# Two-layer GLA and mixture-of-experts kernel: modulation columns turned one place later, a fourteenth weight piece, and the output gate's products behind the routing

## The chip, the cores and the metric

The kernel runs on one core of one Trainium2 chip. The metric is device time in microseconds of one execution; the change is judged by the median of several executions of each kernel on the same chip.

## The reference, cut to what matters

Two layers work on 256 latent tokens and 256 context tokens of width 1024, all in fp32. Each layer takes a modulation of 6 x 1024 numbers for each stream, `silu(c) @ w_mod[i] + b_mod[i]`; layer 0 has a dense SwiGLU, layer 1 the choice of 2 of 8 experts.

```python
sh1, sc1, gt1, sh2, sc2, gt2 = jnp.split((silu_c @ w_mod[i] + b_mod[i])[:, None, :], 6, axis=-1)
p = split_proj(modulate(rmsnorm(x, g_mix_pre[i]), sh1, sc1) @ w_in[i])
...
x = x + gt1 * rmsnorm(y_x, g_mix_post[i])
x = x + gt2 * rmsnorm(ffn(modulate(rmsnorm(x, g_ffn_pre[i]), sh2, sc2)), g_ffn_post[i])
```

## The kernel before, in words

**Layout.** Tokens run along the columns: `xT`, `hT` and `mixT` hold 8 tiles of 128 features by 512 tokens (context first). Layer 1 has no context after its scan, so its later parts work on 256 columns. Five engines run instruction streams written by hand and meet at semaphores. PSUM has 8 banks `ps[0]` to `ps[7]`. The list `plan()` (L211 to L322) names every PSUM tile in TensorE's order, with its bank: `rot()` deals banks 0 to 3 in turn, other tiles have fixed ones. `begin` (L812) makes TensorE wait until every earlier tile of that bank has been read out (`drained`), and TensorE takes its stream in order, so all that follows waits too:

```python
def begin(name, ahead=0):
    ...
        pe.wait_ge(drained[bank_of[name]], nth_of[name])
```

**Modulation.** `w_mod` comes in 24 chunks of 2 MB, (layer, 0 to 11). For each chunk TensorE makes a row tile `mrow` (`mod_rows`, L870: 16 products of 512 columns), ScalarE copies it to the one row buffer `mrow` in SBUF (`take_rows`, L1658; before it overwrites the buffer it waits until the chunk before has been turned), TensorE turns that buffer into columns (`mod_cols`, L882: waits for the copy, then 4 transposes into a tile `mcol`), and VectorE adds groups, bias and gain into `modv` (`take_mods`, L2094; its first instruction, L2104, reads the bank out). Chunks are dealt to places between the other work (`MODS`, L59): "keys", "added" and "states" around the scan of layer 0, "outputs" ahead of the output projection, "residual" behind it, "entry" ahead of the dense SwiGLU, "second" behind it; "entry1", "keys1", "states1" and "last" in layer 1. `mods` (L889) at a place issues row tiles and, one behind, column tiles, and ends with the columns of its own last chunk.

**The place "outputs".** It has chunks (0, 10), (0, 11) and (1, 0), and banks 4, 5, 6, 7 dealt in turn (L295). In TensorE's stream it stands between the sums of squares of the four heads (`oss`, L1107) and the output projection `y` (L1111 to L1129: for each of 8 tiles 24 products of 512 columns, the first three tiles' halves on the short-conv rows first). VectorE meanwhile works through `head(0)` to `head(3)` (L2305) with splits of the first three `y` weight tiles between, and calls `take_mods(*MODS["outputs"])` behind `head(3)` (L2333).

**Layer 1's end.** Behind `y` of layer 1 come the sum of squares `yss`, the place "last" (chunks (1, 10) and (1, 11), both turned), the squares of the new residual (`ssq`, L1132), and on VectorE `add_branch`, `take_mods`, eight products of the identity with the output gate (`gate_diag`, L2352) and `normalise`. ScalarE modulates; TensorE makes the gate's rows (`gate`, L1179), the router's logits (`lg`), the token rows (`ht`) and the counts (`pos`). VectorE chooses experts and writes one-hot rows (`select`, L2436), TensorE gathers tokens (L1212), and the experts begin.

**Experts.** Each expert's weights are 42 pieces of 1 MB (`ORDER`, L107). Piece n goes into slot n mod `ESLOTS`: twelve slots in `ring`, the thirteenth in `mixT` (`piece_words`, L667). SyncE issues the pieces in order (L765 to L785); a slot's first piece waits for what the slot held, later ones for the release of the piece `ESLOTS` before (`wait_free`). Piece 0 waits for the last `y` tile of layer 1. The program holds three forms of an expert: over 128 tokens (`big`), 65 to 128 (`mid`, weights split into high and low parts by ScalarE L1858 and VectorE L1974, TensorE L1364, L1366 and L1372) and up to 64 (`few`, TensorE L1272 and L1312). The inputs here take `mid` and `few` in turn, then `few`.

Of the kernel before, what the change touches and what calls it, by code (L numbers as in the profile page):

```python
# [61 lines left out]
        "states1": ((1, 9),), "last": ((1, 10), (1, 11))}  # L62

# [27 lines left out]
ESLOTS = RINGW // PIECE + 1  # L91
# [119 lines left out]
def plan():  # L211
# [11 lines left out]
    def mods(place, banks=None):  # L223

        at = [0]

        def nxt():
            at[0] += 1
            return rot() if banks is None else banks[(at[0] - 1) % len(banks)]

        chunks = MODS[place]
        for n, ch in enumerate(chunks):
            use(("mrow", *ch), nxt(), ("mod", *ch))
            if n:
                use(("mcol", *chunks[n - 1]), nxt())
        use(("mcol", *chunks[-1]), nxt())
# [12 lines left out]
    for L in range(DEPTH):  # L249
# [69 lines left out]
    use(("pos",), 7)  # L319
    for i in range(4):  # L320
        use(("out", i), (0, 1, 4, 5)[i])
# [3 lines left out]
def hybrid_backbone(nc, x, c, ctx_in, c_ctx, w_mod, b_mod, g_mix_pre, g_mix_post, w_in, w_decay, b_decay, gla_norm,  # L325
# [35 lines left out]
    with ExitStack() as stack:  # L361
# [18 lines left out]
        with nc.sbuf_tensor("below_rounded", [P, JF * TOK], F32):  # L380
            with nc.sbuf_tensor("work_rounded", [P, 14336 - JF * TOK], F32R) as work_r:
                pass
        work = sb("work", [P, 14336])
# [68 lines left out]
        yslot = part(5120, 2, D)  # L452
# [9 lines left out]
        slotno = part(13312, 256)  # L462
        before = part(13568, P)
        tie = part(13696, NE * NE)
        rank_words = part(13760, 2, TT, NE * NE)
# [261 lines left out]
        def _(sp):  # L727
# [32 lines left out]
            for e in range(NE):  # L760
# [48 lines left out]
        def _(pe):  # L809
# [150 lines left out]
            for L in range(DEPTH):  # L960
# [118 lines left out]
                for pairs in ((0,), (1,)) if L == 0 else ((0, 1),):  # L1079
                    heads = [2 * r + p for r in pairs for p in range(2)]  # L1080
                    accs = {h: begin(("o", L, h), 2 * L + i) for i, h in enumerate(heads)}
# [49 lines left out]
                mods("residual" if L == 0 else "last")  # L1131
                square_sum(("ssq", 2 * L + 1), KD, n)  # L1132
                if L == 0:
# [41 lines left out]
            pe.wait_ge(gate_diag_ready, 1)  # L1175
            for i in range(2):
                acc = begin(("gate", i))
                for j in range(4):
                    ins = pe.matmul(acc[:, j * P:(j + 1) * P], ones[:], gate_diag[:, 4 * i + j, :], start=True,  # L1179
                                    stop=True)  # L1180
                end(ins)

# [24 lines left out]
            for b in range(8):  # L1207

                pe.wait_ge(drained[b], max(nth_of[n] for n in tile_at if bank_of[n] == b and tile_at[n] < at[0]) + 1)
            pe.wait_ge(route_ready, 1)  # L1210
# [131 lines left out]
            def few_end(e):  # L1342

                H = FEW
                add_slots(e, lambda s, half: yslot[H * half:H * half + H, 0, 0:512],
                          lambda s, half: swt_up[H:2 * H, :] if half else swt[0:H, e % 2, :], 1)
                last_gather(e)
# [97 lines left out]
            def mid_end(e):  # L1445

                add_slots(e, lambda s, half: yslot[:, 0, half * 512:(half + 1) * 512],
# [4 lines left out]
            def big(e):  # L1452
# [79 lines left out]
                add_slots(e, lambda s, half: yslot[:, s, half * 512:(half + 1) * 512],  # L1532
# [6 lines left out]
            gather(0, 1)  # L1539
            outs_at = at[0]  # L1540
# [16 lines left out]
        def _(act):  # L1557
# [123 lines left out]
            for L in range(DEPTH):  # L1681
# [102 lines left out]
                take_rows(*MODS["residual" if L == 0 else "last"])  # L1784
                for k in range(KD):
                    act.wait_ge(res_ready, 2 * L * KD + k + 1)
                    square(xT[:, k, c0:], n)
                inverse_rms(("ssq", 2 * L + 1), n, D)
# [20 lines left out]
            for i in range(2):  # L1809
                wait_tile(act, ("gate", i))  # L1810
                drains(act.copy(gate_rows[:, 4 * i:4 * i + 4, :],
                                bank(("gate", i))[:].rearrange("p (k n) -> p k n", k=4)), ("gate", i))
            act.wait_ge(logits_in, 2)
            act.activation(small[:, 4:6, :], small[:, 2:4, :], ACT.Exp).then_inc(ex_ready, 1)
            for i in range(4):
                wait_tile(act, ("ht", i))
                drains(act.copy(htok[:, i // 2, (i % 2) * 512:(i % 2 + 1) * 512], bank(("ht", i))[:]), ("ht", i))
            act.wait_ge(route_ready, 1)
# [22 lines left out]
            def few_end(e):  # L1841

                act.wait_ge(y_ready, STEPS * (e + 1))
                act.copy(yslot[0:FEW, 0, 0:512], ps[0][0:FEW, :]).then_inc(y_scalar, STEPS)

            def mid(e):
# [37 lines left out]
                act.copy(yslot[:, 0, 0:512], ps[0][:]).then_inc(y_scalar, STEPS)  # L1884
# [38 lines left out]
        def _(dve):  # L1923
# [210 lines left out]
            for L in range(DEPTH):  # L2134
# [3 lines left out]
                if L:  # L2138
                    normalise(2 * L, 0, (x_low, in_high), (("qk", 1, 3),))
                    split_in(("v", 1, 0), ("v", 1, 1))  # L2140
                    take_mods(*MODS["entry1"])
# [118 lines left out]
                take_mods(*MODS["keys1" if L else "keys"])  # L2260
                conv(3)
                if L == 0:
                    take_mods(*MODS["added"])
# [37 lines left out]
                take_mods(*MODS["states1" if L else "states"])  # L2301
# [30 lines left out]
                if L == 0:  # L2332
                    take_mods(*MODS["outputs"])  # L2333
# [20 lines left out]
                normalise(2 * L + 1, c0, None if L else (x_low, x_high))  # L2354
                if L == 0:
                    take_mods(*MODS["entry"])
# [20 lines left out]
                    take_mods(*MODS["second"])  # L2377
# [71 lines left out]
            def arrange():  # L2449
# [4 lines left out]
                words = yslot[:, 0, 0:7 * R * R].rearrange("p (k a b) -> p k a b", k=7, a=R)  # L2454
# [82 lines left out]
            def few_end(e):  # L2537
# [3 lines left out]
                dve.tensor_copy(yslot[H:2 * H, 0, 0:512], ps[0][H:2 * H, :]).then_inc(y_vector, STEPS)  # L2541
                add_slots(e)

            def mid(e):
# [43 lines left out]
                dve.tensor_copy(yslot[:, 0, 512:1024], ps[1][:]).then_inc(y_vector, STEPS)  # L2588
# [3 lines left out]
            def big(e):  # L2592
# [11 lines left out]
                def add(s):  # L2604
                    for b in SPANS[s]:
                        for t in range(2):
# [3 lines left out]
                            for half in range(2):  # L2610
                                y = yslot[:, t, half * 512:(half + 1) * 512]
# [79 lines left out]
```

## Time and profile before

| | us |
|---|---|
| median of 3 runs | 1744.21 |
| lowest and highest of them | 1742.09, 1745.59 |
| the profiled execution | 1743.79 |
| its span, first to last instruction | 1742.0 |
| TensorE busy in the span | 1640.8 |
| VectorE busy, ScalarE busy | 954.8, 536.9 |

The page of the profile gives each engine's busy time, the span in 40 slices, the chain of work that ended last, and the costliest groups of instructions. In a timeline a row is a start, a duration, the engine, the line, the operation, the tile written and read, the shape and how many such instructions follow each other; in brackets stands how long the engine was idle before the first of them and who released it. The rows of windows give a stretch, the busy time of each engine in it, the granted TensorE clock (1.00 is 2.4 GHz, 0.50 is 1.2 GHz), the DMA engines' share and the bytes per second. Times in the rows are microseconds from the span's start.

### The profile page before, as it was taken

Reading aid. Unit: us, or ns where it says so; the run is one execution under the profiler, and the core shown is the slowest. Engines: PE = TensorE matmul, PEld = TensorE weight load, DVE = VectorE, ACT = ScalarE, POOL = GpSimd, SP = SyncE. Lnnn points to the kernel's source line nnn. Section 1 sums busy time; section 2 is a strip of 40 time slices with the busy share of each in tenths; the row PEclk is TensorE's granted clock in tenths of the full one; section 3 lists DMA queues with packets and bytes.
Section 4 is the critical chain, followed back from the end, with each engine's and each line's share of the span. In section 5 each row is a group of like instructions: output and inputs, shape, how many; then the busy total and the mean of one; then the engine's idle time right before and its main releaser. Section 6 shows DMA issues by size and latency. Waiting matters only on the chain.

```text
span 1742.0 us, 21264 instructions
## 1 busy us (share of the span) xinstructions
PE 1640.8 (94%) x8432; PEld 1123.7 (65%) x8432; DVE 954.8 (55%) x1343; ACT 536.9 (31%) x682; POOL 4.0 (0%) x13
## 2 busy tenths in 40 slices
PE   6999999999999999998999999999989999888886
PEld 3788675788888885797788833887338873333322
DVE  4588775544445776698698712986129951110102
ACT  4421243400000005414577501774027730000001
POOL 0000000000000000000000000000000000000000
PEclk9999999999999999999999999999999999999999
DMA  9320785333321326327599999999999999999996
GB/s 361 135 97 1 285 296 192 99 97 97 97 97 37 133 70 223 115 80 290 230 376 376 346 391 408 412 408 412 414 407 412 409 407 405 408 412 409 410 415 270
DMA packets 160619, 476.26 MB, mean 273 GB/s; under 512 B 10002, under 2 KB 33012, under 8 KB 146164
## 3 DMA queue, kind: packets, MB, share of 16 engines
q1 hardware_dynamic: 158688, 474.24, 71.0%
q8 instruction: 77, 1.26, 0.3%
q10 hardware_dynamic: 1812, 0.41, 0.1%
q14 instruction: 42, 0.34, 0.1%
HBM read 473.58 MB, written 1.05 MB: 272 GB/s over the span
## 4 chain that ended last, share of the span: by engine, by line
PE 71%; SPq 12%; DMA 6%; DVE 5%; issue 3%; ACT 2%; ACTq 0%; DVEq 0%; POOL 0%; POOLq 0%
PE ps L914 10%; PE ps L915 10%; PE ps L916 10%; SPq L781 10%; PE ps L1372 7%; PE ps L1364 6%; PE ps L1366 6%; PE ps L1272 6%; DMA ring<-in_e_w 4%; SPq L785 2%; PE ps L1312 2%; PE ps L878 2%; PE ps L837 2%; DMA ring<-in_w_in 1%; PE ps L1218 1%
## 5 line engine op out<-in xcount | busy, mean ns | idle before, releaser
L1272 PE MATMUL ps<-ring,work 128*64 128x512 f32 x1040 | 259.7, 612 | 35.7 <-DMA ring<-in_e_w 28.8
L2530 DVE TENSOR_TENSOR norms<-work,ps 64x256 f32<-64x256 f32 x70 | 29.7, 424 | 327.7 <-ACT work L1835 326.2
L1272 PEld LDWEIGHTS ps<-ring,work 128*64 128x64 f32 x1040 | 83.9, 141 | 184.7 <-issue 181.6
L914 PE MATMUL ps<-ring_rounded 128*128 128x512 f32 (+1 forms) x536 | 190.6, 356 | 2.9 <-DVE norms L2312 1.6
L1974 DVE TENSOR_TENSOR ring_rounded<-ring,hT_rounded 128x2048 fp32r<-128x2048 f32 x77 | 174.3, 2286 | 18.9 <-ACT hT_rounded L1858 18.8
L916 PE MATMUL ps<-ring_rounded 128*128 128x512 f32 (+1 forms) x472 | 163.3, 346 | 0.0
L1858 ACT CAST hT_rounded<-ring 128x2048 fp32r<-128x2048 f32 x77 | 146.4, 1915 | 33.2 <-PE ps L1366 19.0
L916 PE MATMUL ps<-mixT_rounded,ring_rounded 128*128 128x512 f32 x328 | 127.6, 389 | 0.0
L1312 PE MATMUL ps<-ring,mixT 128*64 128x512 f32 x520 | 118.0, 596 | 4.6 <-DMA ring<-in_e_w 4.4
L914 PE MATMUL ps<-mixT_rounded,work_rounded 128*128 128x512 f32 x304 | 118.3, 389 | 0.0
L915 PE MATMUL ps<-hT_rounded,work_rounded 128*128 128x512 f32 x304 | 118.3, 389 | 0.0
L914 PEld LDWEIGHTS ps<-ring_rounded 128*128 128x128 f32 x536 | 101.3, 189 | 19.4 <-DVE norms L2312 2.3
L1971 DVE CAST work_rounded<-ring 128x1024 fp32r<-128x1024 f32 (+1 forms) x63 | 37.7, 598 | 113.2 <-PE ps L916 113.2
L1974 DVE TENSOR_TENSOR ring_rounded<-ring,ring_rounded 128x1024 fp32r<-128x1024 f32 (+1 forms) x89 | 97.0, 1091 | 3.8 <-ACT ring_rounded L1636 1.7
L916 PEld LDWEIGHTS ps<-ring_rounded 128*128 128x128 f32 x472 | 89.3, 189 | 11.0
L1974 DVE TENSOR_TENSOR ring_rounded<-ring,norms_rounded 128x2048 fp32r<-128x2048 f32 x39 | 89.2, 2287 | 11.5 <-ACT norms_rounded L1858 11.5
L915 PE MATMUL ps<-hT_rounded,ring_rounded 128*128 128x512 f32 (+1 forms) x280 | 95.4, 341 | 0.0
L1312 PEld LDWEIGHTS ps<-ring,mixT 128*64 128x64 f32 x520 | 36.9, 137 | 77.6 <-issue 66.1
L1364 PE MATMUL ps<-hT_rounded,work_rounded 128*128 128x512 f32 x216 | 85.2, 395 | 0.0
L1366 PE MATMUL ps<-hT_rounded,work_rounded 128*128 128x512 f32 x216 | 84.2, 390 | 0.0
L1372 PE MATMUL ps<-ring_rounded,work_rounded 128*128 128x512 f32 x308 | 82.9, 391 | 0.3 <-DVE ring_rounded L1974 0.3
L1858 ACT CAST norms_rounded<-ring 128x2048 fp32r<-128x2048 f32 x39 | 74.7, 1916 | 13.5 <-PE ps L1366 10.9
(295 smaller groups left out, 2713.6 us busy)
## 6 DMA issues: line engine op xcount, KB each, us to landing
ring<-in_e_w SPq DMA_DIRECT2D x311, 1024.0 KB, 18.3
ring<-in_w_mod SPq DMA_DIRECT2D x24, 2048.0 KB, 11.2
mixT<-in_e_w SPq DMA_DIRECT2D x25, 1024.0 KB, 18.4
ring<-in_w_in SPq DMA_DIRECT2D x12, 2048.0 KB, 8.8
ring<-in_w SPq DMA_DIRECT2D x22, 1024.0 KB, 7.9
ring<-in_w_out SPq DMA_DIRECT2D x4, 2048.0 KB, 15.5
ring<-in_w SPq DMA_DIRECT2D x4, 2048.0 KB, 7.7
ring<-in_w SPq DMA_DIRECT2D x2, 1536.0 KB, 9.6
```

Of the source, the lines that this page charges most:

```text
L781: sp.dma_start(dst.rearrange("p (k n) -> p k n", k=tiles), src).then_inc(piece_in[s], 16)
L914: pe.matmul(acc, w_high_, x_high_, start=first, stop=False)
L915: pe.matmul(acc, w_high_, x_low_, start=False, stop=False)
L916: return pe.matmul(acc, w_low_, x_high_, start=False, stop=last)
L1272: ins = pe.matmul(narrow_bank(b)[H * w:H * w + H, :], xsel[:, k, 0:H], piece_words(e, pair[w])[:, at_:at_ + BLK], start=(k == 0), stop=(k ...
L1312: ins = pe.matmul(ps[0][H * half:H * half + H, :], eh[:, b % 2, ((j % 2) * 2 + j // 2) * H:][:, 0:H], piece_words(e, key)[:, o:o + BLK], s ...
L1364: pe.matmul(outs[q], high[q], w_high_[:, cols], start=q < first, stop=False, skip_group_check=True)
L1366: ins = pe.matmul(outs[q], low[q], w_high_[:, cols], start=False, stop=False, skip_group_check=True)
L1372: ins = pe.matmul(outs[q], high[q], w_low_[:, q * BLK:(q + 1) * BLK], start=False, stop=q >= 4 - last, skip_group_check=True)
L1858: act.copy(highs[at_ % HIGHS], piece_words(e, ORDER[n])).then_inc(high_ready, 1)
L1971: return dve.tensor_copy(dst, src)
L1974: return dve.tensor_tensor(dst, src, high, ALU.subtract)
```

## The change

Four things are done.

1. A place's last chunk is turned at the next place (`LATE`, `turned_at`): at each place from "added" to "states1" the first column tile is that of the place before, and a place that has a follower ends without its own last chunk's columns. TensorE, VectorE and `plan()` follow this; the banks handed to each place are as they were, and so are the spots in VectorE's and ScalarE's streams.
2. `ESLOTS` grows from 13 to 14; the new slot lies at the end of `work`, which is 1024 columns longer. Some small tables move for it.
3. In "last", chunk (1, 11) is turned behind the sum of squares; ScalarE copies its row behind the squares, and VectorE takes it, and makes `gate_diag`, behind `normalise`.
4. The gate's products go from ahead of the logits to behind `pos`, into banks 0 and 1, and ScalarE's copies of them behind the copies of the token rows. TensorE waits for these copies behind the second half of the first gather.

```diff
+LATE = {"added": "keys", "states": "added", "outputs": "states", "residual": "outputs", "entry": "residual",
+        "second": "entry", "entry1": "second", "keys1": "entry1", "states1": "keys1"}
+
+def turned_at(place):
+
+    chunks = MODS[place]
+    if place in LATE.values():
+        chunks = chunks[:-1]
+    if place in LATE:
+        chunks = MODS[LATE[place]][-1:] + chunks
+    return chunks
...
-ESLOTS = RINGW // PIECE + 1
+ESLOTS = RINGW // PIECE + 2
+WORK = 15360
...
-        chunks = MODS[place]
-        for n, ch in enumerate(chunks):
+        turns = iter(turned_at(place))
+        for n, ch in enumerate(MODS[place]):
             use(("mrow", *ch), nxt(), ("mod", *ch))
-            if n:
-                use(("mcol", *chunks[n - 1]), nxt())
-        use(("mcol", *chunks[-1]), nxt())
+            if n or place in LATE:
+                use(("mcol", *next(turns)), nxt())
+        for ch in turns:
+            use(("mcol", *ch), nxt())
...
-            mods("last", (6, 7))
+            first, second = MODS["last"]
+            use(("mrow", *first), 6, ("mod", *first))
+            use(("mrow", *second), 7, ("mod", *second))
+            use(("mcol", *first), 6)
         use(("ssq", 2 * L + 1), 5)
+        if L:
+            use(("mcol", *second), 7)
...
-    for i in range(2):
-        use(("gate", i), (4, 7)[i])
     use(("lg",), 6)
     for i in range(4):
         use(("ht", i), rot())
     use(("pos",), 7)
+    for i in range(2):
+        use(("gate", i), i)
...
+            if s == ESLOTS - 2:
+                return (rounded_words if of is ring_r else spare_words)[:, 0:PIECE]
             if s == ESLOTS - 1:
-                return (rounded_words if of is ring_r else spare_words)[:, 0:PIECE]
+                return work_r[:, last_place - JF * TOK:] if of is ring_r else work[:, last_place:]
...
-                        wait_tile(sp, ("mcol", 1, 11) if s == ESLOTS - 2 else ("y", 1, KD - 1))
+                        wait_tile(sp, ("mcol", 1, 11) if s == ESLOTS - 3 else ("y", 1, KD - 1))
...
             def mods(place):
-                chunks = MODS[place]
-                for n, ch in enumerate(chunks):
+                turns = iter(turned_at(place))
+                for n, ch in enumerate(MODS[place]):
                     mod_rows(*ch)
-                    if n:
-                        mod_cols(*chunks[n - 1])
-                mod_cols(*chunks[-1])
+                    if n or place in LATE:
+                        mod_cols(*next(turns))
+                for ch in turns:
+                    mod_cols(*ch)
...
-            pe.wait_ge(gate_diag_ready, 1)
-            for i in range(2):
-                acc = begin(("gate", i))
...
             gather(0, 0)
             turn_weights(0)
             gather(0, 1)
+            for i in range(2):
+                pe.wait_ge(drained[bank_of["gate", i]], nth_of["gate", i] + 1)
...
-                take_rows(*MODS["residual" if L == 0 else "last"])
+                take_rows(*(MODS["residual"] if L == 0 else MODS["last"][0:1]))
                 for k in range(KD):
                     act.wait_ge(res_ready, 2 * L * KD + k + 1)
                     square(xT[:, k, c0:], n)
+                if L:
+                    take_rows(*MODS["last"][1:2])
...
                 if L == 0:
-                    take_mods(*MODS["outputs"])
+                    take_mods(*turned_at("outputs"))
...
-                take_mods(*MODS["residual" if L == 0 else "last"])
+                take_mods(*(turned_at("residual") if L == 0 else MODS["last"][0:1]))
+                normalise(2 * L + 1, c0, None if L else (x_low, x_high))
                 if L:
+                    take_mods(*MODS["last"][1:2])
                     dve.wait_ge(mod_ready, 12 * DEPTH)
                     for k in range(KD):
                         ins = dve.tensor_scalar(gate_diag[:, k, :], ident[:], modv[:, 1, 5, k, 1:2], None, ALU.mult)
                     ins.then_inc(gate_diag_ready, 1)
-                normalise(2 * L + 1, c0, None if L else (x_low, x_high))
```

The remaining `take_mods` calls of VectorE change from `MODS[...]` to `turned_at(...)` in the same way, in their old spots; TensorE's stream in "last" and the gate's products follow `plan()`.

## Rows read from the trace of the kernel before

**Rows 1.** The page: GB/s in 40 slices, and the chain's shares by engine.
```profile
GB/s 361 135 97 1 285 296 192 99 97 97 97 97 37 133 70 223 115 80 290 230 376 376 346 391 408 412 408 412 414 407 412 409 407 405 408 412 409 410 415 270
...
PE 71%; SPq 12%; DMA 6%; DVE 5%; issue 3%; ACT 2%; ACTq 0%; DVEq 0%; POOL 0%; POOLq 0%
```

**Rows 2.** Windows, last layer's end and experts: PE, PEld, DVE, ACT, POOL busy, clock, DMA.
```profile
845.00:880.00 35.00, 31.07 (x187) 24.10 (x186) 26.09 (x94) 21.96 (x36) 0.00 (x0) 0.85 0.99 389
880.00:1002.00 122.00, 122.00 (x568) 99.52 (x568) 102.15 (x64) 80.86 (x55) 0.00 (x0) 1.00 0.97 362
1002.00:1726.00 724.00, 673.12 (x3050) 362.38 (x3046) 281.04 (x271) 210.93 (x195) 0.00 (x0) 0.98 1.02 408
```

**Rows 3.** Waits of SyncE's queue in 878 to 1002: us in total, times, longest.
```profile
SPq L781 <- PE ps L1372: 80.1, 28, 14.1
SPq L785 <- PE ps L1372: 34.1, 14, 3.4
```

**Rows 4.** TensorE's timeline: last turn of "keys", scan, heads, "outputs", first product of `y`.
```profile
201.78 0.63 PE L886 MATMUL ps<-ident,ring 128*128 128x128 f32 x4 [0.82 <-ACT ring L1664]
202.25 1.91 PE L1053 MATMUL ps<-ident,work 128*128 128x128 f32 x16
...
209.69 4.59 PE L1068 MATMUL ps<-work 64*64 64x128 f32 x128
...
219.74 1.95 PE L1084 MATMUL ps<-work 128*128 128x128 f32 x16
...
234.00 3.64 PE L878 MATMUL ps<-ring,csil 128*32 128x512 f32 x32
...
241.91 0.48 PE L914 MATMUL ps<-ring_rounded 128*128 128x512 f32 x1
```

**Rows 5.** VectorE's timeline: first row of the scan of states, first turn of "states".
```profile
210.90 0.49 DVE L2287 COPY hT<-ps 128x128 f32<-128x128 f32 x2 [0.64 <-PE ps L1068]
...
220.32 0.19 DVE L2104 TENSOR_REDUCE modv<-ps 128x8 f32<-128x32 f32 x1
```

**Rows 6.** VectorE's timeline: first row of head(0), first turn of "outputs".
```profile
234.10 0.69 DVE L2312 TENSOR_TENSOR norms<-norms,ps 128x512 f32<-128x512 f32 x1 [8.43 <-PE ps L837]
...
249.97 0.18 DVE L2104 TENSOR_REDUCE modv<-ps 128x8 f32<-128x32 f32 x1
```

**Rows 7.** Windows of TensorE alone: busy, granted clock, DMA share and GB/s.
```profile
10.00:16.00 6.00, 6.00 (x41) 1.00 1.07 362
860.00:880.00 20.00, 17.80 (x100) 0.74 1.02 407
1270.00:1280.00 10.00, 6.42 (x22) 0.83 1.06 395
```

**Rows 8.** ScalarE's timeline in "entry": the row copy and what follows it.
```profile
302.92 0.59 ACT L1664 COPY ring<-ps 128x512 f32<-128x512 f32 x1 [0.53 <-PE ps L878]
303.40 1.09 ACT L1622 ACTIVATE mixT_rounded<-hT,modv 128x256 fp32r<-128x256 f32 x2
```

**Rows 9.** TensorE's and ScalarE's timelines in "keys1": second row tile, first copy.
```profile
796.08 1.92 PE L878 MATMUL ps<-ring,csil 128*32 128x512 f32 x16 [0.70 <-DMA ring<-in_w_mod]
...
796.36 0.56 ACT L1664 COPY ring<-ps 128x512 f32<-128x512 f32 x1
```

**Rows 10.** TensorE's timeline at layer 1's end: last turn, gate, counts, first gather.
```profile
851.16 0.63 PE L886 MATMUL ps<-ident,ring 128*128 128x128 f32 x4 [0.82 <-ACT ring L1664]
...
856.28 1.95 PE L1179 MATMUL ps<-xT,ones 128*128 128x128 f32 x16
...
866.91 0.57 PE L1206 MATMUL ps<-small,ones 128*128 128x8 f32 x2
869.40 3.75 PE L1218 MATMUL ps<-work 128*128 128x128 f32 x16 [1.92 <-DVE work L2446]
```

**Rows 11.** VectorE's timeline there: gate_diag and the logits.
```profile
853.66 1.66 DVE L2352 TENSOR_SCALAR xT<-ident,modv 128x128 f32<-128x128 f32 x8
...
862.77 0.17 DVE L2387 COPY small<-ps 128x16 f32<-128x16 f32 x1 [2.12 <-PE ps L1187]
```

More of the change, by code:

```diff
@@ L380, in hybrid_backbone @@
         with nc.sbuf_tensor("below_rounded", [P, JF * TOK], F32):
-            with nc.sbuf_tensor("work_rounded", [P, 14336 - JF * TOK], F32R) as work_r:
+            with nc.sbuf_tensor("work_rounded", [P, WORK - JF * TOK], F32R) as work_r:
                 pass
-        work = sb("work", [P, 14336])
+        work = sb("work", [P, WORK])
         norms, norms_r = sb_twice("norms", [P, 6, TOK])
@@ L451, in hybrid_backbone @@
         xsel2 = part(JF * TOK + 1024, KD, P)
-        yslot = part(5120, 2, D)
+        yslot, yslot2 = work[:, 5120:5120 + D], norms[:, 2:4, :].rearrange("p a b -> p (a b)")
         swt = part(7168, 2, SEQ)
@@ L461, in hybrid_backbone @@
         esg = part(10240, 2, BLK)
[L462 to L465, printed above, removed]
+        slotno = part(6144, 256)
+        before = part(6400, P)
+        tie = part(6528, NE * NE)
+        rank_words = part(6592, 2, TT, NE * NE)
+        last_place = WORK - PIECE
         spare_words = mixT[:, :, :].rearrange("p a b -> p (a b)")
@@ L1080, in _ @@
                     heads = [2 * r + p for r in pairs for p in range(2)]
-                    accs = {h: begin(("o", L, h), 2 * L + i) for i, h in enumerate(heads)}
+                    accs = {h: begin(("o", L, h), (1 + len(turned_at("states1"))) * L + i) for i, h in enumerate(heads)}
                     for h in heads:
@@ L1130, in _ @@
                 last_square(("yss", 2 * L), n)
-                mods("residual" if L == 0 else "last")
+                if L == 0:
+                    mods("residual")
+                else:
+                    first, second = MODS["last"]
+                    mod_rows(*first)
+                    mod_rows(*second)
+                    mod_cols(*first)
                 square_sum(("ssq", 2 * L + 1), KD, n)
+                if L:
+                    mod_cols(*second)
                 if L == 0:
@@ L1171, in _ @@
                     mods("second")
-            pe.wait_ge(gate_diag_ready, 1)
-            for i in range(2):
-                acc = begin(("gate", i))
[L1178 to L1181, printed above, removed]
             acc = begin(("lg",))
@@ L1209, in _ @@
                 pe.wait_ge(drained[b], max(nth_of[n] for n in tile_at if bank_of[n] == b and tile_at[n] < at[0]) + 1)
+            pe.wait_ge(gate_diag_ready, 1)
+            for i in range(2):
+                acc = begin(("gate", i))
+                for j in range(4):
+                    ins = pe.matmul(acc[:, j * P:(j + 1) * P], ones[:], gate_diag[:, 4 * i + j, :], start=True,
+                                    stop=True)
+                end(ins)
             pe.wait_ge(route_ready, 1)
@@ L1539, in _ @@
             gather(0, 1)
+            for i in range(2):
+                pe.wait_ge(drained[bank_of["gate", i]], nth_of["gate", i] + 1)
             outs_at = at[0]
@@ L1807, in _ @@
                     take_rows(*MODS["second"])
[L1809 to L1812, printed above, removed]
             act.wait_ge(logits_in, 2)
@@ L1817, in _ @@
                 drains(act.copy(htok[:, i // 2, (i % 2) * 512:(i % 2 + 1) * 512], bank(("ht", i))[:]), ("ht", i))
+            for i in range(2):
+                wait_tile(act, ("gate", i))
+                drains(act.copy(gate_rows[:, 4 * i:4 * i + 4, :],
+                                bank(("gate", i))[:].rearrange("p (k n) -> p k n", k=4)), ("gate", i))
             act.wait_ge(route_ready, 1)
@@ L1843, in few_end @@
                 act.wait_ge(y_ready, STEPS * (e + 1))
-                act.copy(yslot[0:FEW, 0, 0:512], ps[0][0:FEW, :]).then_inc(y_scalar, STEPS)
+                act.copy(yslot[0:FEW, 0:512], ps[0][0:FEW, :]).then_inc(y_scalar, STEPS)
             def mid(e):
@@ L1883, in mid @@
                 act.wait_ge(y_ready, STEPS * e + STEPS // 2)
-                act.copy(yslot[:, 0, 0:512], ps[0][:]).then_inc(y_scalar, STEPS)
+                act.copy(yslot[:, 0:512], ps[0][:]).then_inc(y_scalar, STEPS)
                 return narrow_next
@@ L2140, in _ @@
                     split_in(("v", 1, 0), ("v", 1, 1))
-                    take_mods(*MODS["entry1"])
+                    take_mods(*turned_at("entry1"))
                 wait_tile(dve, ("a", L))
@@ L2259, in _ @@
                                       ALU.mult).then_inc(state_ops, 1)
-                take_mods(*MODS["keys1" if L else "keys"])
+                take_mods(*turned_at("keys1" if L else "keys"))
                 conv(3)
                 if L == 0:
-                    take_mods(*MODS["added"])
+                    take_mods(*turned_at("added"))
                 dve.wait_ge(state_exp, 6 * L + 6)
@@ L2300, in _ @@
                     output_low(0, 1)
-                take_mods(*MODS["states1" if L else "states"])
+                take_mods(*turned_at("states1" if L else "states"))
                 for i in range(4):
@@ L2376, in _ @@
                     add_branch(1, lambda k: ("y2", k), 0)
-                    take_mods(*MODS["second"])
+                    take_mods(*turned_at("second"))
             dve.wait_ge(iota2_done, 3)
```

17 lines of the change are left out of this document (9 added, 8 removed).

## The prediction

> **What bounds the kernel now.** I read the slices of the page first. From slice 23 on the DMA engines move about 410 GB/s, and the chain gives 71% to TensorE and 12% to SyncE's queue [rows 1]: two regimes. The windows cut them. From 845 to 880 the queue fills the ring, from 880 to 1002 it moves only 362 GB/s, from 1002 to the last landing 408 GB/s without a break [rows 2]. In the middle stretch SyncE waits for TensorE to release pieces, 80.1 and 34.1 us in all [rows 3]: the ring is full and TensorE sets the pace. From about 1002 on the stream alone does, and a piece of 1.049 MB costs 1.049 / 408 = 2.57 us. So the end is fixed by how early TensorE's chain reaches the second expert, plus how many pieces the ring holds then. All that happens ahead of 845 moves the end one for one: piece 0 waits for layer 1's last `y` tile, so the stream starts later by as much.
>
> **Turning one place later, part by part.** Ahead of 845 TensorE is nearly always busy, and the removed waits stand in its timeline: 0.82 us ahead of a place's last turn, in "keys" as in the others [rows 4]; with the restart I count 0.9, and a turn itself 0.55.
>
> "keys" loses one wait and one turn: 1.5 us earlier. "added" keeps two turns but not the wait: 0.9 earlier. So the products that feed the scan (209.69) come 2.4 earlier, and VectorE's scan with them: it starts 1.21 behind them and takes 9.42 [rows 4, 5]. Here a bank binds. The tiles of "states" take the four rotating banks as row, turn, row, turn; before, it was row, row, turn, turn. The second head's bank now holds the turn of chunk (0, 7), which VectorE reads out behind the scan, at 220.32 - 2.4 + 0.2 = 218.1. The heads begin at 218.15, not 219.74: 1.6 earlier, not 3.3.
>
> **The place "outputs" holds the largest term.** It has four banks and now six tiles in this order: row 10 (bank 4), turn 9 (5), row 11 (6), turn 10 (7), row (1, 0) (4), turn 11 (5). Turn 11 needs bank 5 read out, and turn 9 is read by VectorE's first reduce of this place, which stands behind head(3). Before, the second round of banks 4 and 5 fell on rows 10 and 11, which ScalarE copies at once. VectorE's heads run from 234.10 to that reduce at 249.97, driven by ScalarE's roots and their own splits, not by `y`; all of it comes 1.6 earlier, so the bank is free at 249.97 - 1.6 + 0.2 = 248.6 [rows 6]. TensorE reaches turn 11 after three rows of 1.8 and two turns of 0.55 from 234.00 - 1.6: at 238.9 [rows 4]. It idles 9.7 us there, and all of `y` is queued behind it. Turn 0.5, so `y` begins at 249.1 instead of 241.91: **+7.2 us**, the 1.6 included. Nothing gives it back: `y` was an unbroken run of products before, and needs the heads' splits no more than then. ScalarE and VectorE wait for `y`.
>
> The clock comes on top. After an idle of 3.58 us in the window from 1270, the mean granted clock was 0.83, that is 3.4 us at the lower level; around the choice of experts 0.74 of 20 us, that is 10.4 us; but at the kernel's start the work behind 9.85 us of idling ran at 1.00 [rows 7]. Bounds 0 and 5.2 (half of 10.4, products twice as long); I take the nearest, an idle inside dense work: half of 3.4, +1.7. The Trainium skill, TensorE: Matmul & The Clock Gate, Part 1, says that "the default state is throttled, and activity releases the throttle", so the wait itself should drop the clock; the row at the start speaks against it, the one at 1270 for it. By the page the sum has this term, by the start's row it is 1.7 us less.
>
> "residual", "entry" and "entry1" lose the wait on TensorE, but ScalarE's row copy waits for the turn of the chunk before, which used to be done long ago and now follows the row tile. The copy comes one turn later, about 0.5, and ScalarE goes straight from it into the squares or the modulation that TensorE waits for: in "entry" 302.92 into 303.40 [rows 8], alike in the two others. Three times +0.5, bounds -0.9 (the wait alone counts) and +0.66. "second" copies its first row late anyway, behind gating: 0, bounds -0.5 and +0.5.
>
> "keys1": TensorE waited for a chunk's DMA until 796.08; now the second row tile has the first one's bank, which ScalarE leaves at 796.36 + 0.56 [rows 9]: +0.9, less the wait and turn at the end, 1.45, and VectorE frees the turn's bank a little late: -0.3, bounds -1.4 and +0.9. "states1" turns two chunks instead of one before the second half of the heads, +0.55 of work with the same wait for a copy: +0.5, bounds 0 and +0.6.
>
> **Layer 1's end.** One turn with its wait leaves the path ahead of the squares: 0.82 + 0.6 [rows 10], -1.4; the row copy moved behind the squares lies in ScalarE's wait for the sum. VectorE now has the turn (0.6) and `gate_diag` (1.66) behind normalise, where it idled 2.12 before the logits [rows 11]: +0.2. The gate's products, 1.95 at full clock, leave a stretch where they cost nothing and go between the counts' end at 867.5 and the gather at 869.40, after an idle of 1.92 of which the read-out of `pos` takes 0.3 [rows 10]. At full clock that is +0.2, at half, as the gather's 3.75 shows, up to +2.1; in exchange they may bring the clock back before the gather, -1.3. ScalarE's two copies lie beside the gather. I take +0.6, so -0.6 for this part; bounds -2.5 and +1.2. The moved wait for chunk (1, 11) on SyncE's queue costs nothing: eleven pieces are in the queue by then.
>
> **The fourteenth piece** puts one more piece in at the last moment at which the ring is full: -2.57, bounds -2.57 and 0 (if the stream had slack later on).
>
> Sum: 7.2 + 1.7 + 1.5 + 0 - 0.3 + 0.5 - 0.6 - 2.57 = **+7.4 us**. The profiled execution took 1743.79 (span 1742.0 and 1.8 around it), 0.4 below the median of 1744.21. Predicted median 1744.21 + 7.4 = **1751.6**. All low ends together give about 1743, all high ends about 1761; for several independent terms 1748 to 1756 is likely.
>
> **Rivals.** *The bank is free in time* (not slower). If VectorE reached the first reduce of "outputs" before TensorE reached turn 11, the wait would be none. Then `y` begins 1.6 earlier, held by VectorE's splits, and the sum is -1.6 + 1.5 - 0.3 + 0.5 - 0.6 - 2.57 = -3.1: 1741.1. It decides as soon as the reduce comes about 8 us sooner. For it: the change removes nine waits. Against: the reduce's spot is unchanged and the heads ahead of it fill VectorE [rows 6]. 10%.
>
> *The lower clock lasts.* If TensorE stays at half speed behind the wait as around the choice of experts (10.4 us), and the gate's products run slowly in front of the gather, the sum rises by 3.5 and 1.8: 1757. For it: the 0.74 [rows 7]. Against: `y` is dense, the routing is not. 7%.
>
> *The ring's piece buys nothing*, because the stream could be slowed again by a full ring behind 1002. Then +2.57: 1754.2. Against: 408 GB/s throughout [rows 2]. 5%.
>
> **How the numbers follow.** 78% for the forecast. About 0.2%, 3.5 us, is what can be told from no change, so "same" is 1740.7 to 1747.7. Faster takes half of the first rival, 5%; same the other half and the forecast's low tail, 12%; slower the rest, 83%. The range 1747 to 1757 leaves out the first rival and thin tails on either side.
>
> **What would show it.** In the changed kernel's timeline TensorE's first turn that waits in "outputs" has an idle of 9 to 10 us in front of it, released by VectorE's L2104-like reduce, and the first product of `y` stands near 249; the granted clock in the stretch behind it tells the second term. The last `y` tile of layer 1 should end near 855 instead of 845, the windows from 1002 on should still show 408 GB/s, and the distance from that `y` tile to the last landing should shrink by 3.2. No idle in "outputs" proves me wrong; so does an idle that `y` makes good.

## The result and the profile after

The changed kernel takes 1756.28 us (median of 6 runs, 1753.53 to 1757.80) against 1745.07 for the kernel before (6 runs on the same chip): 1.0063 times as long, 95% interval 1.0049 to 1.0077, so 11.2 us slower. The forecast was 1751.6 in a range of 1747 to 1757. The profiled execution of the changed kernel is its shortest run, 1753.53; against the profiled execution of before that is 9.74 us, and the steps below are measured on these two.

The slices of GB/s and the shares of the chain on the page of the profile, to be read against [rows 1]:

```profile
GB/s 360 132 97 1 293 284 134 155 96 97 96 97 37 132 49 217 123 97 285 169 402 370 353 376 410 411 407 412 412 408 412 408 411 406 409 412 408 411 415 272
...
PE 71%; SPq 14%; DVE 5%; DMA 5%; issue 3%; ACT 2%; ACTq 0%; DVEq 0%
```

The two regimes, TensorE's pace and then the stream's, are still there. TensorE's timeline shows the heads and the place "outputs", against [rows 4]:

```profile
218.60 2.02 PE L1108 MATMUL ps<-work 128*128 128x128 f32 x16 [0.90 <-DVE modv L2140]
...
232.93 1.92 PE L901 MATMUL ps<-ring,csil 128*32 128x512 f32 x16
...
237.81 1.92 PE L901 MATMUL ps<-ring,csil 128*32 128x512 f32 x16
249.16 1.11 PE L909 MATMUL ps<-ident,ring 128*128 128x128 f32 x4 [9.43 <-DVE modv L2140]
249.93 0.78 PE L938 MATMUL ps<-ring_rounded 128*128 128x512 f32 x1
```

and VectorE's timeline shows the release, against [rows 6]:

```profile
248.31 0.69 DVE L2010 TENSOR_TENSOR mixT_rounded<-mixT,ring_rounded 128x512 fp32r<-128x512 f32 x1
248.92 0.18 DVE L2140 TENSOR_REDUCE modv<-ps 128x8 f32<-128x32 f32 x1
```

The third row tile ends near 239.7, the turn behind it starts at 249.16, as soon as VectorE's reduce has read bank 5. Turn and first product take 1.11 and 0.78 where the kernel before shows 0.63 and 0.48: the lower clock. Windows of the changed kernel over that stretch, ahead of it and over `y` (columns as in [rows 2]):

```profile
242.03:252.27 10.24, 3.11 (x10) 2.63 (x11) 8.13 (x19) 0.59 (x1) 0.00 (x0) 0.50 1.08 366
232.00:242.00 10.00, 7.74 (x59) 2.26 (x58) 8.69 (x13) 5.88 (x10) 0.00 (x0) 1.00 0.88 319
249.93:296.50 46.57, 46.57 (x198) 37.43 (x196) 19.73 (x27) 10.48 (x23) 0.00 (x0) 0.97 0.22 76
```

TensorE was granted 1.2 GHz from 242.03, some 2.3 us after its last product, to 252.27, some 3.1 us after it had started again. The Trainium skill (TensorE: Matmul & The Clock Gate, Part 1) says that activity releases a throttle that is the default; this trace agrees: 1.00 in the row ahead of the idle, 0.50 from its third microsecond on.

In "residual", "entry" and "entry1" TensorE now waits for ScalarE; its rows show it in front of the squares (302.84) and of the first products of two projections (314.76 and 698.90):

```profile
302.84 7.67 PE L860 MATMUL ps<-norms,ones 128*128 128x512 f32 x16 [1.35 <-ACT norms L1627]
...
310.44 1.92 PE L901 MATMUL ps<-ring,csil 128*32 128x512 f32 x16
312.30 0.66 PE L909 MATMUL ps<-ident,ring 128*128 128x128 f32 x4
314.76 0.47 PE L948 MATMUL ps<-mixT_rounded,work_rounded 128*128 128x512 f32 x1 [1.81 <-ACT mixT_rounded L1656]
...
698.90 0.36 PE L948 MATMUL ps<-ring_rounded 128*128 128x256 f32 x1 [1.81 <-ACT ring_rounded L1656]
```

and in ScalarE's rows of "entry", against [rows 8]:

```profile
313.04 0.58 ACT L1698 COPY ring<-ps 128x512 f32<-128x512 f32 x1 [1.15 <-PE ps L909]
313.53 1.09 ACT L1656 ACTIVATE mixT_rounded<-hT,modv 128x256 fp32r<-128x256 f32 x2
```

ScalarE's copy is released by the turn (L909), no longer by the row tile, and the modulation for which TensorE waits is behind the copy. At layer 1's end, TensorE, against [rows 10]:

```profile
866.49 0.63 PE L909 MATMUL ps<-ident,ring 128*128 128x128 f32 x4
868.88 5.93 PE L1211 MATMUL ps<-wr,hT 128*128 128x8 f32 x32 [1.76 <-ACT hT L1660]
874.67 3.65 PE L1219 MATMUL ps<-ident,hT 128*128 128x128 f32 x16
...
880.90 3.37 PE L1238 MATMUL ps<-xT,ones 128*128 128x128 f32 x16 [0.64 <-DVE cnt_i L2465]
884.11 1.95 PE L1250 MATMUL ps<-work 128*128 128x128 f32 x16
```

The logits (L1211) start earlier by 1.4, counted from the issue of piece 0, which follows layer 1's last `y` tile, but take 5.93 instead of 3.96; the gate's products (L1238, 3.37) delay the gather to 884.11, which then runs in 1.95 instead of 3.75. Behind it stand the windows, against [rows 2], and the waits of SyncE's queue from 890 to 1027, against [rows 3]:

```profile
890.57:1027.00 136.43, 136.43 (x624) 105.71 (x626) 107.55 (x70) 83.41 (x57) 0.00 (x0) 1.00 0.97 366
1027.00:1736.56 709.56, 659.02 (x3002) 357.96 (x2998) 278.09 (x266) 210.77 (x195) 0.00 (x0) 0.99 1.02 409
```

```profile
SPq L804 <- PE ps L1404: 78.2, 28, 12.4
SPq L808 <- PE ps L1404: 34.1, 14, 3.4
```

The ring fills and waits for TensorE as before, and the stream is as fast. The table splits the 9.74 between the two profiled executions, each measured stretch counted between the starts of named rows:

| step | predicted | measured |
|---|---|---|
| heads earlier (219.74 to 218.60; "outputs" 234.00 to 232.93) | -1.6 (in the +7.2) | -1.1 |
| "outputs" to "residual": 53.69 to 63.60 | +8.8 and clock 1.7 | +9.9 |
| "residual", "entry", "entry1": 5.59 to 6.31, 3.71 to 4.32, 3.71 to 4.32 | +1.5 | +1.9 |
| lower clock in "entry1" (0.50 for 3.4 us from 699.4): its first product to "keys1", 105.30 to 105.95 | none | +0.7 |
| "second" | 0 | 0.0 |
| "keys1", "states1" | -0.3, +0.5 | -0.4, +0.6 |
| layer 1's end: piece 0 to the experts' first low product (L1372, now L1404), 32.62 to 33.90 | -0.6 | +1.3 |
| from there to the last landing, 849.16 to 845.99 | -2.57 | -3.2 |
| sum | +7.4 | +9.7 |

### The profile page after: what moved, and what is told of

Same layout as the page of the kernel before. It is cut to its first block, busy times and chain, and to the rows that moved or that the text cites. A ratio compares the mean times of both kernels' runs of the same rounds, so it can differ in the third digit from the quotient of the medians.

```text
span 1751.7 us, 21265 instructions
## 1 busy us (share of the span) xinstructions
PE 1643.0 (94%) x8432; PEld 1127.7 (64%) x8432; DVE 955.3 (55%) x1343; ACT 537.3 (31%) x682; POOL 4.1 (0%) x13
## 4 chain that ended last, share of the span: by engine, by line
PE 71%; SPq 14%; DVE 5%; DMA 5%; issue 3%; ACT 2%; ACTq 0%; DVEq 0%
SPq L804 11%; PE ps L938 10%; PE ps L940 10%; PE ps L939 10%; PE ps L1304 7%; PE ps L1404 7%; PE ps L1396 6%; PE ps L1398 6%; SPq L808 3%; DMA ring<-in_w_mod 2%; PE ps L1344 2%; PE ps L860 2%; DMA ring<-in_e_w 1%; DMA work<-in_e_w 1%; PE ps L901 1%
## 5 line engine op out<-in xcount | busy, mean ns | idle before, releaser
L1304 PE MATMUL ps<-ring,work 128*64 128x512 f32 x960 | 222.3, 611 | 34.0 <-DMA ring<-in_e_w 31.5
L1304 PEld LDWEIGHTS ps<-ring,work 128*64 128x64 f32 x960 | 73.4, 140 | 170.3 <-issue 169.2
L2010 DVE TENSOR_TENSOR ring_rounded<-ring,hT_rounded 128x2048 fp32r<-128x2048 f32 x72 | 163.1, 2289 | 16.9 <-ACT hT_rounded L1894 16.8
L1894 ACT CAST hT_rounded<-ring 128x2048 fp32r<-128x2048 f32 x72 | 136.7, 1915 | 30.7 <-PE ps L1398 18.1
L1344 PE MATMUL ps<-ring,mixT 128*64 128x512 f32 x480 | 109.1, 596 | 4.0 <-DMA ring<-in_e_w 3.9
L2010 DVE TENSOR_TENSOR ring_rounded<-ring,norms_rounded 128x2048 fp32r<-128x2048 f32 x36 | 82.4, 2290 | 9.6 <-ACT norms_rounded L1894 9.6
L1404 PE MATMUL ps<-ring_rounded,work_rounded 128*128 128x512 f32 x288 | 77.7, 392 | 0.6 <-DVE ring_rounded L2010 0.4
L1876 ACT COPY mixT<-ps 128x256 f32<-128x256 f32 x35 | 11.7, 374 | 212.4 <-PE ps L1331 212.3
```

Of the source, the lines that this page charges most:

```text
L1304: ins = pe.matmul(narrow_bank(b)[H * w:H * w + H, :], xsel[:, k, 0:H], piece_words(e, pair[w])[:, at_:at_ + BLK], start=(k == 0), stop=(k ...
L1344: ins = pe.matmul(ps[0][H * half:H * half + H, :], eh[:, b % 2, ((j % 2) * 2 + j // 2) * H:][:, 0:H], piece_words(e, key)[:, o:o + BLK], s ...
L1404: ins = pe.matmul(outs[q], high[q], w_low_[:, q * BLK:(q + 1) * BLK], start=False, stop=q >= 4 - last, skip_group_check=True)
L1894: act.copy(highs[at_ % HIGHS], piece_words(e, ORDER[n])).then_inc(high_ready, 1)
L2010: return dve.tensor_tensor(dst, src, high, ALU.subtract)
```

## The experiments

Each kernel was run with the kernel before on the same chip. Times are medians, ratios those to the kernel before.

**1. The parts alone.** `chain` has change 1 alone, `piece` change 2 alone, `end` changes 3 and 4 alone.

```diff
 chain:  +LATE = {...}, turned_at(), mods() and take_mods(*turned_at(...)); nothing else of the change
 piece:  -ESLOTS = RINGW // PIECE + 1
         +ESLOTS = RINGW // PIECE + 2      (and its slot, its tables); nothing else
 end:    "last" turned as in the change, gate's products behind pos; nothing else
```

> The kernel before with the later turns alone (13 pieces in the ring, layer 1's end as before). If the prediction's terms hold and add up: 7.2 + 1.7 + 1.5 - 0.3 + 0.5 = 10.6 us over the kernel before, about 1755.7; the trace of the changed kernel, where the last y tile of layer 1 ends 11.6 later than before, says 1756.7. The idle in 'outputs' should be the 9.4 us seen there. Rival: most of the loss belongs to layer 1's end or to the ring, and the later turns alone cost under 6 us (below 1751).

> The kernel before with the fourteenth piece alone. Theory: one piece's time less, 2.57 us, so about 1742.5, with the windows from 1002 on at 408 GB/s as before. Rival: a full ring later on eats it, and the time stays at 1745.

> The kernel before with the two edits at layer 1's end alone (last squares ahead of the last turn, gate's products behind the counts). The prediction had -0.6: 1744.5. The trace of the changed kernel says otherwise: from the last y tile to the first low product of the experts it took 34.10 us where the kernel before took 32.82, so +1.3: 1746.4, with TensorE's granted clock at half from the middle of the logits on, and the gate's products taking over 3 us. If the lower clock there comes from the chain's lateness and not from these edits, the clock falls as late as before and the time is 1743 to 1744.5.

Measured: `chain` 1757.22, ratio 1.0074 (1.0060 to 1.0087), that is +13.0 us; `piece` 1741.77, 0.9986 (0.9977 to 0.9995), -2.4; `end` 1745.57, 1.0007 (0.9998 to 1.0016), +1.4, an interval that holds zero. Together +12.0, where the changed kernel measured +11.2: the parts add up, and the loss is the later turns. `chain` is above either figure that was expected of it, within the spread of its runs (1755.15 to 1758.50). In `piece` the stream from 1002 on moves 409 GB/s, as fast as before.

For layer 1's end the windows from piece 0 to the experts' first low product tell more than the medians. Of the changed kernel:

```profile
856.67:890.57 33.90, 30.64 (x177) 24.24 (x175) 23.79 (x93) 19.67 (x35) 0.00 (x0) 0.80 0.99 389
```

of `chain`, with the old end:

```profile
857.37:891.25 33.88, 30.12 (x177) 23.91 (x176) 23.78 (x93) 19.88 (x35) 0.00 (x0) 0.80 0.99 390
```

of `piece`, with the old end:

```profile
844.30:876.28 31.98, 27.88 (x176) 21.70 (x174) 23.68 (x93) 20.11 (x35) 0.00 (x0) 0.89 0.99 388
```

and of `end`, with the new one:

```profile
847.69:879.67 31.98, 27.86 (x177) 21.41 (x176) 23.68 (x93) 20.45 (x35) 0.00 (x0) 0.89 0.99 389
```

At a mean granted clock of 0.80 old and new end take 33.9, at 0.89 both 31.98. Two more executions fit: `bank` (experiment 2) with the new end at 0.89 takes 31.98, `noend` (experiment 6) with the old end at 0.84 takes 32.64, as the kernel before (32.62). So the new end as a whole gains nothing that these runs can tell, and the +1.3 of the profiled execution goes with the lower clock, which came out at 0.80 in an execution with the old end too.

**2. One bank.** `bank` is the changed kernel with one list altered, `wait` the kernel before with the wait put into it and nothing of the change. The list is dealt in turn, so `(4, 5, 6, 7)` gives six tiles the banks 4, 5, 6, 7, 4, 5: `bank` differs from that in the sixth tile, `wait` in the fifth.

```diff
 bank:   -            mods("outputs", (4, 5, 6, 7))
         +            mods("outputs", (4, 5, 6, 7, 4, 6))
 wait:   -            mods("outputs", (4, 5, 6, 7))
         +            mods("outputs", (4, 5, 6, 7, 6, 5))
```

> The changed kernel with one list altered: the banks of the six tiles of 'outputs' are 4, 5, 6, 7, 4, 6 in place of 4, 5, 6, 7, 4, 5, so that the last turn takes a bank that ScalarE has copied out. Theory: the bank read out by VectorE behind head(3) is the whole cause; the idle of 9.4 us goes, y begins near 240.3 instead of 249.7, the half-speed stretch behind it goes too (1.5): 1756.3 - 9.4 - 1.5 = 1745.4. Rival: y is held anyway, by VectorE's heads and splits, and the wait only moves to y: 1753 or more.

> The kernel before with one list altered: the six tiles of 'outputs' take the banks 4, 5, 6, 7, 6, 5 in place of 4, 5, 6, 7, 4, 5, so that the fifth tile, the turn of chunk (0, 11), waits for the bank of the turn of chunk (0, 10), which VectorE reads out behind head(3). Nothing of the change is in it. Theory: VectorE's reduce at 249.97 frees the bank near 250.2; turn 0.6, copy and its wait 0.8, last turn 0.6: y begins at 252.2 instead of 241.9, +10.3, and the lower clock behind the idle adds 0.8: about 1755.5, slightly less than the later turns alone cost. Rival: the later turns are needed for the loss, y makes the wait good: under 1748.

Measured: `bank` 1743.75, 0.9998 (0.9989 to 1.0007): by the two ratios 11.3 us less than the changed kernel, 9.9 of them from "outputs" to "residual" (234.04 to 287.75, as long as before). `wait` 1758.66, 1.0078 (1.0063 to 1.0092): 13.7 more than before, above the 1755.5 expected. In its profiled execution 12.2 of them lie between "outputs" and "residual" (234.73 to 300.59). TensorE's rows of `bank` where the wait was, and in the second tile of `y`:

```profile
240.78 0.66 PE L909 MATMUL ps<-ident,ring 128*128 128x128 f32 x4
241.34 0.47 PE L938 MATMUL ps<-ring_rounded 128*128 128x512 f32 x1
...
247.64 0.47 PE L938 MATMUL ps<-ring_rounded 128*128 128x512 f32 x1 [0.58 <-issue]
```

and of `wait`:

```profile
250.96 1.12 PE L886 MATMUL ps<-ident,ring 128*128 128x128 f32 x4 [10.10 <-DVE modv L2104]
252.89 1.08 PE L886 MATMUL ps<-ident,ring 128*128 128x128 f32 x4 [0.82 <-ACT ring L1664]
253.63 0.78 PE L914 MATMUL ps<-ring_rounded 128*128 128x512 f32 x1
```

One number in a list of banks takes the idle away, and one number puts it into a kernel that never had it. The rival falls, but for a remnant: in `bank` the second tile of `y` starts at 247.64 after an idle of 0.58, and VectorE's row shows a split of weights that ends at 247.54 (246.31 and 1.23). That VectorE holds the tile is not tested.

**3. The clock behind the wait.** `rowfill` is the changed kernel, with the row tile of chunk (1, 0) made six times, so that TensorE multiplies where it idled.

```diff
+                for again in range(6 if (layer, i) == (1, 0) else 1):
                     for kk in range(2):
                         for g in range(4):
```

> The changed kernel, but TensorE makes the row tile of chunk (1, 0) six times over (the same numbers each time), 9 us of products where it idled 9.4 us ahead of the last turn of 'outputs'. Theory: the wait itself is unchanged (the turn starts at about 249.2 as before it), but the granted clock stays at 1.00 from 242 to 252, and y's row-to-row stretch is 0.8 shorter: 1755.3. Rival: the clock falls without the idle too: no change, 1756.3.

Measured: 1754.40, 1.0052 (1.0036 to 1.0068), 1.9 less than the changed kernel, though the two intervals overlap. The windows tell more:

```profile
242.03:252.27 10.24, 9.40 (x85) 3.52 (x78) 9.55 (x21) 0.59 (x1) 0.00 (x0) 1.00 0.89 286
251.12:296.70 45.58, 45.58 (x203) 36.65 (x204) 19.93 (x29) 10.47 (x23) 0.00 (x0) 1.00 0.27 95
```

The clock stays at 1.00, so the idle was what lowered it. From the first row of "outputs" (234.47) to that of "residual" (296.66) it takes 62.19, where the changed kernel takes 63.60: the lower clock cost 1.4, and the wait without it 62.19 - 53.69 = 8.5.

**4. ScalarE's row copies.** `short` is the changed kernel with the later turns only where ScalarE is not late, and the banks of "outputs" mended for its seven tiles.

```diff
+LATE = {"added": "keys", "states": "added", "outputs": "states", "states1": "keys1"}
...
+            mods("outputs", (4, 5, 6, 7, 4, 6, 4))
```

> The changed kernel with the banks of 'outputs' mended and the later turns kept only from 'keys' to 'added' to 'states' to 'outputs' and from 'keys1' to 'states1'; 'outputs' turns its own last chunk, 'residual', 'entry', 'second' and 'entry1' are as in the kernel before. Theory (ScalarE's row copy one turn later costs in 'residual', 'entry' and 'entry1' what the traces of the kernels with the whole chain show: 0.75, 0.6 and 1.15): against the kernel with only the banks mended (1743.75) -2.5 there, -0.6 in 'keys1', +0.6 for the turn that 'outputs' gets back: about 1741.3, and from one row tile to the next these three stretches are as long as before. Rival: those stretches are longer for another reason (the missing turns behind them, the clock): no gain, 1743.5 or more.

Measured: 1740.12, 0.9972 (0.9962 to 0.9983), by the ratios 4.5 us less than `bank`, and less than the kernel before. The rows of "entry" in `short`:

```profile
299.63 1.93 PE L900 MATMUL ps<-ring,csil 128*32 128x512 f32 x16
302.35 0.63 PE L908 MATMUL ps<-ident,ring 128*128 128x128 f32 x4 [0.80 <-ACT ring L1697]
303.34 0.47 PE L947 MATMUL ps<-mixT_rounded,work_rounded 128*128 128x512 f32 x1 [0.36 <-ACT mixT_rounded L1655]
```

From row tile to product 3.71, as before, where the changed kernel takes 4.32 (310.44 to 314.76): the wait of 0.8 that the change removed and its turn cost less than the wait of 1.81 that replaced them. The rival falls; the gain is above the 2.5 expected, which the two intervals leave possible.

**5. Layer 1's end, split, and mended.** `gate` has the gate's move alone. `fill` is `short` with 16 products of two constants, `ones` and `ident`, into the logits' bank ahead of the logits; they are overwritten.

```diff
 gate:   -    use(("gate", i), (4, 7)[i])          (ahead of lg)
         +    use(("gate", i), i)                  (behind pos; last squares as before)
 fill:   +            for j in range(16):
         +                pe.matmul(acc[:, (j % 4) * P:(j % 4 + 1) * P], ones[:], ident[:], start=True, stop=True)
```

> The kernel before with one edit: the gate's products go from ahead of the logits to behind the counts, with ScalarE's copies behind the token rows; the last squares stay where they were. Theory: both edits at layer 1's end together measured +1.2 (zero to 2.8) because the 1.4 that the squares save is taken back here: without the gate's products TensorE waits longer ahead of the logits and the granted clock falls 2 to 3 us sooner, and the products stand in front of the gather. So alone it costs 1.5 to 2.5: 1745.9 to 1747, and from piece 0 to the first low product it takes 1 to 2 us longer than a kernel before with as long a half-speed stretch. Rival: the products are free behind the counts, and the squares' edit is what gains nothing: 1744.5, within 0.5 of before.

> The kernel named short, and ahead of the logits TensorE makes 16 products of 128 columns of two constants into the logits' own bank (overwritten by the logits), where it waits for ScalarE. Theory: the gate's products, which stood there before, kept the clock up; with their like back the half-speed stretch starts 2 to 4 us later in the choice of experts, and piece 0 to the first low product takes about 30.6 instead of 32 to 34: 1 to 2 us less than short. Rival: the clock falls there because the logits are thin, whatever stands ahead of them: as short, within 0.5.

Measured: `gate` 1747.02, 1.0015 (1.0006 to 1.0024): +2.2. Its window:

```profile
845.86:879.34 33.48, 28.01 (x177) 21.45 (x176) 23.69 (x93) 20.49 (x35) 0.00 (x0) 0.90 0.99 389
```

That is 33.48 at a clock of 0.90, 1.5 more than `piece` and `end` at 0.89. So in single executions with as much time at the lower clock the move of the gate costs 1.5, and the move of the squares gains 1.5; the medians (+2.2 for `gate`, +1.4 for `end`) are too uncertain to show the difference between the two. The rival that the gate's move is free falls, as the interval of `gate` leaves +1.0 at the least. `fill` measured 1740.60, 0.9980 (0.9970 to 0.9991): no better than `short`, against the theory. Its rows:

```profile
855.88 3.74 PE L1208 MATMUL ps<-ident,ones 128*128 128x128 f32 x32
859.45 3.64 PE L1212 MATMUL ps<-wr,hT 128*128 128x8 f32 x32
```

The 16 products, twice as many as the gate's eight, took 3.74, twice the idle of 1.76 that they were to fill, and the logits started 13.87 behind piece 0 instead of 12.22 in `short`. The lower clock came at 868.20, 8.8 behind the logits' start instead of 3.5, and then lay on the gate's products.

**6. A better version.** `best` is `short` with half as many filling products and other banks in "states"; `noend` is `best` with layer 1's end of the kernel before.

```diff
 best:   +            mods("states", [(turn[0] + d) % 4 for d in (0, 2, 1, 3)])
         +            for j in range(8):                (ahead of the logits)
```

> The kernel named short with two more edits: the tiles of 'states' take the rotating banks in the order 0, 2, 1, 3 behind the first, so that the first two heads take banks that ScalarE has copied out and not the one of a turn that VectorE reads behind the scan; and 8 products of two constants (half of the 16 in fill, where they took 3.7 us and pushed the logits back by 1.6) in the logits' bank ahead of the logits. Theory: the heads' wait of 1.1 us for VectorE goes (less where the chunk's DMA is late there), the logits start where they did in short, and the clock falls later: 0.5 to 2 us less than short, 1738 to 1739.6. Rival: VectorE's heads or the DMA take the first, and the clock's drop costs the same wherever it lies: 1740, as short.

> The kernel named best with layer 1's end as in the kernel before (the last squares behind both turns, the gate's products ahead of the logits, no products of constants). Theory: the two edits at the end are worth nothing together and the filling products give back what the gate's move took: 0 to 1.5 us slower than best. Rival: layer 1's end is better as it was: faster than best by over 0.5.

Measured: `best` 1738.71, 0.9961 (0.9947 to 0.9975), `noend` 1740.16, 0.9975 (0.9965 to 0.9985). Both beat the kernel before by some 0.3%, but neither can be told from `short` or from the other. The heads' row of `best`:

```profile
220.02 2.02 PE L1107 MATMUL ps<-work 128*128 128x128 f32 x16 [0.82 <-ACT ring L1699]
```

The wait of 1.14 for VectorE (in `short`, 217.93) became one of 0.82 for ScalarE's copy of a row tile that had itself waited 0.43 for its chunk, where `short` waited 0.21. From the scan's first product to the heads it takes 10.93 (209.09 to 220.02) instead of 11.02 (206.91 to 217.93): 0.1 gained, not 1.1. In the profiled execution of `best` the half-speed stretch began 3.2 behind the logits' start, in spite of the filling products.

## Why the prediction was right, and where it was not

**The largest term held by its mechanism.** Bank 5, read by VectorE behind head(3), stops TensorE: idle 9.43 where 9.7 was forecast, `y` at 249.93 where 249.1 was. `bank` and `wait` show that this one bank is the cause and that `y` makes nothing good; the rival that the bank is free in time falls. The heads start when VectorE has read the turn of "states" out (218.27 and 0.19), as forecast, but 1.1 earlier and not 1.6: the scan's products moved by 2.1 (209.69 to 207.58) and not by 2.4. The term of the clock was 1.7 and measured 1.4 in `rowfill`; the choice of the row at 1270 over that at the start [rows 7] was right in kind. The rival of the lower clock that lasts came half true: 10.24 us at half speed, but only 3.1 of them lay on work.

**The row copies** were the right mechanism, a little too small: 0.7, 0.6 and 0.6 instead of 0.5 each, and `short` has the old lengths again. What was not seen is a stretch of 3.4 us at the lower clock behind the wait in "entry1", 0.7 more. It is not shown that the wait of 1.81 causes it: `chain` and `bank` have such a stretch there too, but `rowfill`, with the same wait, has none and takes 105.30 from the first product to "keys1" as the kernel before.

**Layer 1's end is the step that failed.** It was forecast at -0.6; experiment 1 shows no gain, and the profiled execution lost 1.3 there, so that the distance from layer 1's last `y` tile to the last landing shrank by 1.9 and not by 3.2. Of its terms the squares (-1.4) measured -1.5; the gate's products, taken at +0.6, measured +1.5. They had been priced by where they go, and hardly by where they leave: in `gate` the half-speed stretch starts 2.1 behind the logits' start (861.64 and 859.53) and so lies on the logits and the token rows; in the kernel before it starts 4.9 behind it (863.56 and 858.70). Whether products ahead of the logits hold the clock up is not settled: the stretch begins 1.7 to 4.9 behind the logits' start in the five profiled executions with the gate's products there (`wait` 1.7), 0.7 to 3.5 in the six without (`short` 3.5), and 8.8 and 3.2 in `fill` and `best`. The +1.3 of the profiled execution belongs to no edit that these runs show, since `chain` with the old end shows the same 33.9.

**The fourteenth piece** was given one piece's time, 2.57; `piece` measured -2.4 (the interval leaves -0.9 to -4.0), the profiled executions -3.1 (849.16 to 846.02). The rival that it buys nothing falls.

**The sum** came out 2.3 low against the profiled execution: 1.9 at layer 1's end, 0.7 for the clock in "entry1", and the rest nearly cancels. The median of the changed kernel lies another 2.7 above its profiled execution (that of the kernel before 1.3 above its own); what the longer runs lost, and where, stays open. So the median stands 4.7 above the forecast and 0.7 below the end of the range: direction and main cause were foreseen, but that it lies inside owes something to luck. The low end of "about 1743" is added up wrongly, too: with the bound of -0.9 counted at all three places, it is 1741.7.

## What to carry to other kernels

When the order of tiles over a fixed list of banks changes, write out for each tile who reads the bank's last tile, and where that read stands in the reader's own stream: a bank moved from a prompt reader to a late one cost 11 to 14 us here (`bank`, `wait`), and one number in the list took it back. A wait removed from the busiest engine is only gained if no other engine's copy, on which the same engine waits next, moves back by more: here 0.8 was removed and 1.81 came in its place. Products that seem free, because they fill a wait, are to be priced for what the clock and the next stage do without them.

## What was not expected of the hardware

The granted clock around the choice of experts differed from one profiled execution to the next with the same code there: 0.80 in `chain`, 0.84 in the kernel before and 0.89 in `piece`, all with the old end, and the stretch took 33.88, 32.62 and 31.98. A comparison of single executions is uncertain by nearly 2 us for this alone, as much as some of the terms of the sum.

The same holds ahead of "entry1". In the profiled executions of `end`, `wait`, `fill`, `best` and `noend` a stretch of 3.4 us at the lower clock lies on the squares there, and from "second" to "entry1" it takes 16.1; in those of the kernel before, `piece`, `short` and `gate`, with the same work there, TensorE stays at 1.00 and takes 14.6. So 1.5 us differ there too from one execution to the next, and 1.5 of the 13.7 of `wait` may be no part of what its bank costs.
